# Mixture-of-experts weights read once: 32-slot column groups on plain float32 weights

### What does this kernel compute?

```python
D_MODEL, SEQ, D_FF, N_EXPERTS, TOP_K = 1024, 256, 2816, 8, 2

def _swiglu(h, w1, w3, w2):
    return (jax.nn.silu(h @ w1) * (h @ w3)) @ w2

def _moe_swiglu(h, router_w, router_b, w1, w3, w2):
    logits = (h @ router_w).astype(jnp.float32) + router_b.astype(jnp.float32)
    top_vals, top_idx = lax.top_k(logits, TOP_K)
    top_w = jax.nn.softmax(top_vals, axis=-1)
    gates = jnp.sum(jax.nn.one_hot(top_idx, N_EXPERTS, dtype=jnp.float32) * top_w[..., None], axis=-2).astype(h.dtype)
    out = jnp.zeros_like(h)
    for e in range(N_EXPERTS):
        out = out + gates[..., e:e + 1] * _swiglu(h, w1[e], w3[e], w2[e])
    return out
```

### What was edited?

The slots become 23 groups of 32: one for each expert and 15 extra ones, which belong to experts with more than 32 pairs. Weights are used as plain float32, without a split and with one matmul for each product. The layout in memory is by sets: one set has the same 128 rows and 512 columns of all eight experts (2 MB). There are 132 sets, each is read once, into a ring of three, one half issued by SyncE and one by ScalarE. Four groups make a quad: four matmuls with 32 stationary columns each, which write the four 32-row parts of one PSUM bank. Quads 0 and 1 (the eight experts) multiply with the set itself. Quads 2 to 5 multiply with `wx`, into which ScalarE (6) and VectorE (9) copy, for every set, the weights that the 15 extra groups need, chosen by a register. `wx` has one buffer. After every eighth set of the hidden part SiLU, product and a transpose follow for each quad.

```diff
--- before.py
+++ after.py
 MC = 128
 NMC = T2 // MC
 CONV2 = 31
-NBLK = 11
-SLOTS = NBLK * P
+GS = 32
+NX = 15
+SLOTS = (NE + NX) * GS
+NQ = 6
 FSTEP = 256
 NSTEP = DFF // FSTEP
-XT = 6 * NSTEP
-MOE_RAW = 6
-MOE_RING = 4
+SETS1 = NSTEP * KT
+SETS = SETS1 + 2 * FT
+SET_RING = 3
+X_ACT = ((0,), (4, 5), (8, 9), (12,))
+X_DVE = ((1, 2, 3), (6, 7), (10, 11), (13, 14))
...
@@ -2007,72 +2010,91 @@
...
+        xT = sb("xT", [P, KT, SLOTS], at=x_at)
+        y_hi = sb("y_hi", [P, NQ, 512], F32R, at=x_at)
+        y_lo = sb("y_lo", [P, NQ, 512], F32R, at=x_at + 12288)
+        wx = sb("wx", [P, NX, 512], at=wx_at)
+        spr = sb("spr", [P, NQ, SEG], F32R, at=wx_at + 2048 * NX)
...
+        def copied(which, n, j):
+
+            return n * sum(len(x) for x in which) + sum(len(x) for x in which[:j + 1])
+
+        def set_free(eng, n):
+
+            eng.wait_ge(S("set_base").sem, based(n, 1))
+            eng.wait_ge(S("wx_act").sem, copied(X_ACT, n, 3))
+            eng.wait_ge(S("wx_dve").sem, copied(X_DVE, n, 3))
+
+        def load_half(eng, n, half):
+
+            eng.dma_start(wsets[n % SET_RING][:, 4 * half:4 * half + 4, :].rearrange("p e c -> p (e c)"),
+                          io["wexp"][2 * n + half]).then_inc(set_loaded[n % SET_RING].sem, 16)
         def sp_experts(sp):
-            w = io["wexp"]
-
...
+            for n in range(SETS):
+                if n >= SET_RING:
+                    set_free(sp, n - SET_RING)
+                load_half(sp, n, 0)
+                if n < SET_RING:
+                    load_half(sp, n, 1)
+
+        def set_in(eng, n):
+
+            eng.wait_ge(set_loaded[n % SET_RING].sem, 64 + 32 * (n // SET_RING + 1))
+
+        def quad_done(eng, n, i):
+
+            if i < 2:
+                eng.wait_ge(S("set_base").sem, based(n, i))
+            else:
+                eng.wait_ge(S("set_more").sem, extended(n, i - 2))
...
         def pe_experts(pe):
-            g0 = gcount["pe"]
-            gcount["pe"] += NBLK * NSTEP
...
+            def quad(n, i, lhs, first, last):
+
+                if i >= 2:
+                    pe.wait_ge(S("wx_act").sem, copied(X_ACT, n, i - 2))
+                    pe.wait_ge(S("wx_dve").sem, copied(X_DVE, n, i - 2))
+                for j in range(4 if i < NQ - 1 else 3):
+                    g = 4 * i + j
+                    w = wsets[n % SET_RING][:, g, :] if g < NE else wx[:, g - NE, :]
+                    done = nc.tensor.matmul(ps[32 * j:32 * j + 32, i, :], lhs[:, group(g)], w, start=first, stop=last,
+                                            skip_group_check=True)
+                done.then_inc(*S("set_base" if i < 2 else "set_more").one)
+
+            def turn(t):
+
+                s, i = divmod(t, NQ)
+                bank, r = 6 + i % 2, rows_of(i)
+                if t >= 2:
+                    pe.wait_ge(*S("gt_act" if i % 2 == 0 else "gt_dve").next("pe"))
                 for u in range(2):
-                    last = nc.tensor.transpose(ps[:, 4, u * P:(u + 1) * P], g_f[:, par_, u * P:(u + 1) * P], ident[:])
-                last.then_inc(S("g_turned").sem, 1)
-
-            def out(r, n, m, par_, first, last_):
...
+            def spread(q):
...
+            for s in range(NSTEP):
+                for k in range(KT):
+                    n = s * KT + k
+                    set_in(pe, n)
+                    for i in range(NQ):
+                        if s and k == 0:
+                            pe.wait_ge(*S("h_prod").next("pe"))
+                        quad(n, i, xT[:, k, :], k == 0, k == KT - 1)
+                        if s and k == 0:
+                            turn((s - 1) * NQ + i)
...
+            for h in range(2):
+                for f in range(FT):
+                    n = SETS1 + h * FT + f
+                    set_in(pe, n)
...
+                    for i in range(NQ):
+                        if f == 0 and h == 0:
+                            pe.wait_ge(*S("h_prod").next("pe"))
+                        if f == 0 and h == 1:
+                            pe.wait_ge(S("y_out").sem, S("y_out").start + i + 1)
+                        quad(n, i, gT[:, f, :], f == 0, f == FT - 1)
+                        if f == 0 and h == 0:
+                            turn((NSTEP - 1) * NQ + i)
+                    if h == 1 and f < NQ:
+                        spread(f)
+            pe.wait_ge(*S("x_out").next("pe"))
+            for q in range(NQ):
+                spread(q)
...
+        def copies_of(n, j, evacuate, copy):
+
+            if n > 0 and j == 0:
+                for i in (0, 1):
+                    evacuate(n - 1, i)
+            if n > 0:
+                evacuate(n - 1, j + 2)
+            if n < SETS:
+                copy(n, j)
+
+        def last_set(n):
+
+            if n < SETS1:
+                return n // KT if n % KT == KT - 1 else None
+            return (n - SETS1) // FT if (n - SETS1) % FT == FT - 1 else None
+
+        def turned_set(n):
+
+            return n // KT - 1 if n % KT == 0 and 0 < n <= SETS1 else None
 
         def act_experts(act):
-            base, g0 = BASE["moe"], gcount["act"]
-            gcount["act"] += NBLK * NSTEP
...
+            ids = {x: act.value_load(xi[0:1, x:x + 1], min_val=0, max_val=NE - 1) for part in X_ACT for x in part}
+
+            def copy(n, j):
+
+                if j == 0:
+                    set_in(act, n)
+                if n > 0:
+                    quad_done(act, n - 1, j + 2)
+                for x in X_ACT[j]:
+                    nc.scalar.activation(wx[:, x, :], wsets[n % SET_RING][:, one(ids[x]), :].rearrange("p o c -> p (o c)"),
+                                         ACT.Copy).then_inc(*S("wx_act").one)
+
+            def silu(s, n, i):
+                quad_done(act, n, i)
+                if s * NQ + i >= 2:
+                    act.wait_ge(S("h_prod").sem, s * NQ + i - 1)
+                r = rows_of(i)
+                nc.scalar.activation(msil[r, i % 2, :], ps[r, i, 0:FSTEP], ACT.Silu).then_inc(*S("h_silu").one)
+
+            def gate_rows(s, i):
+                act.wait_ge(S("g_turned").sem, s * NQ + i + 1)
+                r = rows_of(i)
+                nc.scalar.activation(gT[:, 2 * s:2 * s + 2, slots_of(i)],
+                                     ps[:, 6, 0:FSTEP].rearrange("p (u t) -> p u t", u=2)[:, :, r], ACT.Copy
+                                     ).then_inc(*S("gt_act").one)
+
...
+            for n in range(SETS + 1):
+                for j in range(4):
+                    copies_of(n, j, evacuate, copy)
+                    if j == 0 and 0 < n <= SETS - SET_RING:
+                        set_free(act, n - 1)
+                        load_half(act, n - 1 + SET_RING, 1)
...
         def dve_experts(dve, link):
-            base, g0 = BASE["moe"], gcount["dve"]
...
+            ids = {x: dve.value_load(xi[0:1, x:x + 1], min_val=0, max_val=NE - 1) for part in X_DVE for x in part}
+
+            def copy(n, j):
+
+                if j == 0:
+                    set_in(dve, n)
+                if n > 0:
+                    quad_done(dve, n - 1, j + 2)
+                for x in X_DVE[j]:
+                    nc.vector.tensor_copy(wx[:, x, :], wsets[n % SET_RING][:, one(ids[x]), :].rearrange("p o c -> p (o c)")
+                                          ).then_inc(*S("wx_dve").one)
+
+            def product(s, n, i):
+                dve.wait_ge(*S("h_silu").next("dve"))
+                if s:
+                    dve.wait_ge(S("g_turned").sem, s * NQ + i - NQ + 1)
+                r = rows_of(i)
+                nc.vector.tensor_tensor(mg[r, i, :], msil[r, i % 2, :], ps[r, i, FSTEP:2 * FSTEP], ALU.mult
+                                        ).then_inc(*S("h_prod").one)
+
+            def gate_rows(s, i):
+                dve.wait_ge(S("g_turned").sem, s * NQ + i + 1)
+                r = rows_of(i)
+                nc.vector.tensor_copy(gT[:, 2 * s:2 * s + 2, slots_of(i)],
+                                      ps[:, 7, 0:FSTEP].rearrange("p (u t) -> p u t", u=2)[:, :, r]
+                                      ).then_inc(*S("gt_dve").one)
...
+            for n in range(SETS + 1):
+                for j in range(4):
+                    copies_of(n, j, evacuate, copy)
+                if n == 0:
                     dve_gates(dve, link)
...
         def pool_conb(pool):
             pool.wait_ge(*S("arena_free2").next("pool"))
+            pool.dma_start(routing[:], io["routing"]).then_inc(*S("routing").dma)
+            pool.wait_ge(*S("moe_free").next("pool"))
             pool.dma_start(conb[:], io["constsb"]).then_inc(*S("conb").dma)
-            pool.dma_start(slotno[:], io["slotno"]).then_inc(*S("slotno").dma)
 
         IN2 = 24
...
+def expert_sets(w1, w3, w2):
+
+    h = np.stack([w.reshape(2, 4, KT, P, NSTEP, FSTEP) for w in (w1, w3)], 5)
+    h = h.transpose(4, 2, 0, 3, 1, 5, 6).reshape(-1, P, 2048)
+    o = w2.reshape(2, 4, FT, P, 2, 512).transpose(4, 2, 0, 3, 1, 5).reshape(-1, P, 2048)
```

(237 more changed lines are left out.)

276 lines of the change are left out of this document (51 added, 225 removed).

### Where does the old version spend its time?

One profiled execution on the slowest core, in us unless ns is written; L12 is line 12 of the kernel. 1 busy time (PEld: TensorE's weight loads), 2 busy tenths in 40 slices (PEclk: granted clock), 3 DMA queues, 4 the chain that ended last, 5 costly groups with the idle time before them and its releaser, 6 DMA issues.

```text
span 3619.5 us, 70952 instructions
## 1 busy us (share of the span) xinstructions
PE 3402.0 (94%) x27148; PEld 3001.8 (83%) x27148; DVE 2497.9 (69%) x3327; ACT 1878.7 (52%) x2493; POOL 7.6 (0%) x17
## 2 busy tenths in 40 slices
PE   5987988899999988999999999999999999999998
PEld 3865857789898867888888888887998899998898
DVE  3778575555555367899999999997558555557555
ACT  3323231234444354788888888886445644444633
POOL 0000000000000000000000000000000000000000
PEclk8997989999999998999999999999999999999999
DMA  5225041035456303999999999996553354553354
GB/s 202 90 102 192 4 171 37 20 128 184 152 181 210 107 31 127 328 363 361 359 363 362 361 361 363 359 362 224 187 184 117 122 183 154 188 183 123 109 182 156
DMA packets 199351, 723.31 MB, mean 200 GB/s; under 512 B 21888, under 2 KB 25472, under 8 KB 198784
## 3 DMA queue, kind: packets, MB, share of 16 engines
q1 hardware_dynamic: 198576, 714.01, 55.4%
q0 software_dynamic: 592, 6.69, 0.5%
HBM read 719.57 MB, written 1.05 MB: 199 GB/s over the span
## 4 chain that ended last, share of the span: by engine, by line
PE 84%; DVE 9%; ACT 3%; DMA 2%; issue 1%; SPq 1%; DVEq 0%; ACTq 0%
PE ps L306 24%; PE ps L307 24%; PE ps L308 24%; DMA ada_late<-wada 1%; PE ps L1571 1%; PE ps L662 1%; PE ps L530 1%; PE ps L1568 1%; PE ps L1562 1%; PE ps L2243 1%; DVE w_lo L269 1%; PE ps L2192 1%; DVE tt L1659 1%; PE ps L2262 1%; ACT w_hi L265 1%
## 5 line engine op out<-in xcount | busy, mean ns | idle before, releaser
L269 DVE TENSOR_TENSOR w_lo<-w_raw,w_hi 128x1024 fp32r<-128x1024 f32 x529 | 647.4, 1225 | 717.8 <-ACT w_hi L265 714.4
L265 ACT ACTIVATE w_hi<-w_raw 128x1024 fp32r<-128x1024 f32 x529 | 558.6, 1059 | 794.2 <-PE ps L308 738.4
L306 PE MATMUL ps<-a_hi,w_hi 128*128 128x256 f32 (+1 forms) x3012 | 901.4, 299 | 54.1 <-DVE a_lo L557 24.6
L2328 DVE TENSOR_TENSOR mlo<-mraw,mhi 128x1024 fp32r<-128x1024 f32 x726 | 876.8, 1224 | 90.4 <-ACT mhi L2324 61.2
L308 PE MATMUL ps<-a_hi,w_lo 128*128 128x256 f32 (+1 forms) x3012 | 899.9, 299 | 0.0
L307 PE MATMUL ps<-a_lo,w_hi 128*128 128x256 f32 (+1 forms) x3012 | 899.8, 299 | 0.0
L2324 ACT ACTIVATE mhi<-mraw 128x1024 fp32r<-128x1024 f32 x726 | 770.6, 1062 | 178.9 <-PE ps L308 151.4
L306 PEld LDWEIGHTS ps<-a_hi,w_hi 128*128 128x128 f32 x3012 | 583.2, 194 | 78.0 <-issue 52.0
L307 PEld LDWEIGHTS ps<-a_lo,w_hi 128*128 128x128 f32 x3012 | 577.7, 192 | 16.5 <-issue 0.5
L308 PEld LDWEIGHTS ps<-a_hi,w_lo 128*128 128x128 f32 x3012 | 577.4, 192 | 14.7
L306 PE MATMUL ps<-mhi,x_hi 128*128 128x512 f32 x968 | 395.0, 408 | 1.9 <-DVE mlo L2328 1.9
(11 more groups left out here) (503 smaller groups left out, 4360.4 us busy)
## 6 DMA issues: line engine op xcount, KB each, us to landing
mraw<-wexp SPq DMA_DIRECT2D x726, 512.0 KB, 5.3
w_raw<-wstream SPq DMA_DIRECT2D x529, 512.0 KB, 3.3
ada_late<-wada SPq DMA_DIRECT2D x80, 512.0 KB, 6.1
ada_raw<-wada SPq DMA_DIRECT2D x16, 512.0 KB, 9.0
bia<-bias POOLq DMA_DIRECT2D x1, 4096.0 KB, 13.2
con<-consts SPq DMA_DIRECT2D x1, 1824.0 KB, 16.0
conb<-constsb POOLq DMA_DIRECT2D x1, 1224.0 KB, 8.0
hT<-ctxT SPq DMA_DIRECT2D x1, 1024.0 KB, 12.5
```

The costliest lines, as they stand in the source:

```text
L265: nc.scalar.activation(whi[:, slot, :], raw[:, slot, :], ACT.Copy).then_inc(hi_ready.sem, 1)
L269: nc.vector.tensor_tensor(wlo[:, slot, :], raw[:, slot, :], whi[:, slot, :].bitcast(F32), ALU.subtract).then_inc(lo_ready.sem, 1)
L306: nc.tensor.matmul(out, lhs[0], rhs[0], start=start, stop=False, skip_group_check=skip)
L2328: nc.vector.tensor_tensor(mlo[:, slot, :], mraw[:, rslot, :], mhi[:, slot, :].bitcast(F32), ALU.subtract).then_inc(lo_ready.sem, 1)
```

### How fast was the old version?

| | before |
|---|---|
| device time, median of 3 runs | 3622.81 us |
| lowest and highest | 3614.82 and 3623.66 us |
| span of the profiled execution | 3619.5 us |
| TensorE busy | 3402.0 us, 94% |
| VectorE busy | 2497.9 us, 69% |
| ScalarE busy | 1878.7 us, 52% |
| moved by DMA | 723.31 MB, mean 200 GB/s |

### What was expected?

The prediction took the weight load to bound the new expert stage: 700 us for sets, 22 for turns and 15 for filling, spreading and tail make 737 us for 1075, a gain of 338, hence 3285 us (3235 to 3375).

### Did it help?

New time over old: 0.9046, so faster.

| | before | after |
|---|---|---|
| device time, median, run together | 3618.82 us | 3277.21 us |
| lowest and highest | 3614.76 and 3623.66 us | 3267.71 and 3277.40 us |
| ratio, 95% interval | | 0.9046 (0.903 to 0.9062) |
| span of the profiled execution | 3619.5 us | 3265.9 us |
| expert stage, first expert matmul to the first one behind the stage | 1432.89 to 2503.32: 1070.4 us | 1420.64 to 2156.18: 735.5 us |

The stretches of the kernel after, with the columns of the earlier trace rows. The first two are whole periods of eight hidden sets, the third lies in the output part, and the last is the end of the stage.

The account below looks back on a forecast made before the run.

Parts of the forecast that it names:

- the wrong limit: Expert stage after the change: the load of 2.1 MB a set is longest, taken as 5.3 us a set.
- The old limit: Expert stage before the change: TensorE sets the pace, busy for 1034.07 of 1035 us; the splits hide under it.
- the price of a quad: Expert stage: four overlapping 32-column matmuls take 0.58 us of TensorE, six such quads 3.5 us a set.
- sets: Expert stage: 132 sets at 5.3 us each, 700 us.
- turns: Eleven changes between hidden slices serialise TensorE with VectorE, which has little slack: 2 us each, 22 us.
- filling, spreading and tail: Rest of the expert stage: about 15 us, as in the kernel before.
- The pace of the load itself: Expert stage: a queue not held back reaches 406 to 421 GB/s, so 5.1 us a set.
- Copies: Expert stage, per set: VectorE's nine cost at most 4.4 us, ScalarE's six 3.7 us.
- The rival: Single-buffered wx makes copies and quads alternate: 10.3 us a set, stage 1360 us, kernel 3900 us; no separate chance given.
- Gather: Gather and router, 48 us before the expert stage: may give or take a few us.

### Why the time came out as forecast, and which step was wrong

The forecast was 3285 us, and 3277 us was measured. The expert stage was forecast at 737 us and took 735.5 us. But the forecast reached that number with the wrong limit.

**The main cause of the gain: TensorE had less to do.** TensorE sets the pace of the stage both before and after. Before, 11 blocks of 128 slots each went through 132 pieces of 512 weight columns. That is 1452 triples of fp32r matmuls, started 0.233 us apart, so 0.70 us each: about 1017 us. The trace of the kernel before shows the spacing in its first column:

```profile
1599.93 0.40 PE L306 MATMUL ps<-mhi,x_hi 128*128 128x512 f32 x1
1600.17 0.39 PE L307 MATMUL ps<-mlo,x_hi 128*128 128x512 f32 x1
1600.40 0.39 PE L308 MATMUL ps<-mhi,x_lo 128*128 128x512 f32 x1
1600.63 0.40 PE L306 MATMUL ps<-mhi,x_hi 128*128 128x512 f32 x1
```

Now six quads (four float32 matmuls of 32 slots each, side by side), which hold 23 groups of 32 slots, go through the same 132 pieces: 792 quads of 0.861 us, 682 us. The rest of the stage (transposes, start and end) is about 53 us in both kernels. The smaller groups waste fewer slots (736 slots for 512 pairs, where it was 1408). By an estimate at the old price of 0.70 us, six passes for eleven would save about 460 us. Plain float32 costs 0.16 us more for 128 slots than the split triple, which takes back about 127 us. No run used the split triple in column groups, so the two parts were not measured apart. The splits, 876.8 us of work on VectorE, are gone too, but they lay off the path: TensorE had waited for them once in the old stage, for 1.9 us.

**The old limit was read rightly.** TensorE was taken as the pace of the old stage. When the old kernel loaded only half of each tile from the second block on, so that 173 of its 381 MB were not read, it took 3622.07 us, against 3622.51 us unchanged.

**The step that failed: the price of a quad.** The forecast put four 32-column matmuls at 0.58 us and a set (the same rows and columns of all eight experts, six quads) at 3.5 us, and so saw TensorE well below the load. It took the price from 64 profile records of such matmuls in an early stage, 9.2 us busy, as 16 quads. But a float32 matmul leaves two records, so these were 32 matmuls, 8 quads of 1.15 us. That average mixes two prices, as the kernel before shows in its rows one by one:

```profile
11.73 3.64 PE L662 MATMUL ps<-ada_raw,cvp 128*32 128x512 f32 x16 [11.73 <-DMA ada_raw<-wada]
16.81 1.92 PE L662 MATMUL ps<-ada_raw,cvp 128*32 128x512 f32 x16 [1.43 <-DMA ada_raw<-wada]
...
48.13 3.64 PE L662 MATMUL ps<-ada_raw,cvp 128*32 128x512 f32 x32
```

The first two quads took 1.8 us each, and why was not tested; the other six took 0.91 to 0.96 us. The measured price in the expert stage is 0.861 us at clock 1.00, 5.17 us a set. That made TensorE the limit. When two of six quads multiplied 64 of their 512 columns (about 29% fewer columns in the sets), the kernel took 3217.36 us, 60 us less. When instead 101 of the 277 MB of weights were not read, it took 3270.43 us, and the interval of its ratio overlaps that of the change.

**Why the sum still came out: by luck.** The forecast charged 5.3 us a set for a load of 2.1 MB, which is hidden, and TensorE's true 5.17 us lies beside it. The parts of the sum missed in opposite ways: sets 682 us for 700, turns 31 us for 22, filling, spreading and tail about 22 us for 15. The pace of the load itself was judged well at 5.1 us: with TensorE's columns cut, sets came every 5.07 us, at 416 GB/s. The two limits are that close, so easing TensorE alone gave only 60 us, and both cuts together 185 us (3092.45 us). At TensorE's pace the load draws 377 to 399 GB/s and its share reads 0.97 to 1.00, although the time doesn't change when more than a third of it is left out. Page "DMA: Bandwidth & Descriptors" of the Trainium skill, section "Where 436 GB/s comes from", gives about 358 GB/s from HBM to a core, as its half of what two cores share, and 435 GB/s as the limit of the fabric. The 416 GB/s measured here with one core at work lie above the first and below the second, so for a core alone the measurement decides.

**Turns.** Eleven turns (the change from one hidden slice to the next, with SiLU, product and transposes) were charged 2 us each, as TensorE would wait for VectorE, taken to have little slack. They cost 2.8 us each (a period of 44.17 us less 48 quads of 0.861 us), 31 us in all. The chain of waits through a turn holds nothing but TensorE: 2.2 us are its transposes, and the five quads between them take 0.99 us each. VectorE had slack: it was busy for 65% of the time.

**Copies.** VectorE's nine copies were put at 4.4 us and take 3.25 us a set; ScalarE's six take about 3.4 us for 3.7 us. Both wait for TensorE. The rival, that the single buffer of copied weights would make copies and quads take turns (10.3 us a set, 3900 us), did not come about: each part is refilled while the other quads run. TensorE waited 4.8 us for the copies in the whole stage, once, before the first of them, while VectorE read its expert numbers into registers.

**Two queues.** With all loads issued by SyncE the kernel took 3277.18 us, the same as with halves on two engines (3277.21 us). Sharing the issue is no part of the gain.

**Gather.** "A few us either way" was too careful for this part, which sorts the tokens into slots: from its first matmul to the first of the experts it took 24.2 us before (1408.74 to 1432.89) and 13.2 us after (1407.49 to 1420.64), with 736 slots to fill for 1408. These 11 us and the stage's 334.9 us are nearly all of the gain; the part behind the stage was 6.5 us shorter in the profiled executions (1116.2 and 1109.7 us). Its granted clock was 0.97 before and 0.98 after; no run tests whether that is the cause.

### What carries over to other kernels?

Count passes of the stationary side first: where TensorE sets the pace, padding slots cost as much as real ones, and smaller groups that run side by side in column groups take much of the padding away (1408 slots became 736 here). Before pricing an instruction from a profile, compare its count with the program's; a factor of two hid here. Where TensorE and the load both read as full, as here, cut the work of each alone and then of both, to tell which one holds and how near the other is.

### What did the runs show of the hardware?

- A float32 matmul of 512 columns appears as two records of about 592 ns each, and four of them in the four column groups of the array take 0.861 us together at clock 1.00. A single one takes as long: with three of four left out, and 101 MB less read, 43 single matmuls took 37.03 us where 43 quads took 37.04 us, and the kernel took 3280.80 us.
- The same 512 columns in fp32r on the full array start every 0.233 us at clock 1.00. For 128 slots, three of these (0.70 us) are cheaper for TensorE than one pass in float32 by four column groups (0.861 us).
- One core loaded from HBM at 416 to 420 GB/s over stretches of 59 to 122 us once TensorE had fewer columns to multiply, while a DMA share of 0.96 to 1.00 was also shown at 357 to 399 GB/s, where loads were not the limit. The share doesn't tell these cases apart.
- VectorE copied 128x512 float32 every 0.36 us (nine in 3.25 us), ScalarE every 0.54 us (five in 2.71 us).
- 64 columns in place of 512 did not make a quad of float32 matmuls eight times cheaper: between transposes such a quad took 0.25 us and one of 512 columns 0.99 us, in the run with both cuts.
